# Embedding products moved into the add stages, gate weights loaded earlier, and Hyena's first-step rows sent from SBUF to SBUF

## The edit

There are five parts. (1) The products of `p` and `ple_w`, with the sums of their squares, are made in the add stages: TensorE makes a tile between transposes, ScalarE squares it and copies it, and it is stored to DRAM; the layer embedding loads it back and multiplies it by the norm's weights. (2) In the freed room half of the gate weights (first layer embedding), or all of them (the last), are loaded in the projection stage ahead. (3) `x_tm` is read back across the end of the expert stage: VectorE waits for it in the add stage. (4) In the last turn of the experts the up product comes after the down product of the block before, and the last down weights are issued ahead of the load of `x_tm`. (5) The rows of Hyena's first step are stored from SBUF into SBUF, regrouped, in two buffers of 4 MB by job; one of them is `x_tm`, whose contents are parked in DRAM meanwhile; the multipliers `xx` come in pieces through a ring of four.

```diff
 def add_and_norm(...):                       # TensorE
+                pe.wait_ge(p_loaded, 32)
+                product(0)
+                product(1)
                 for n in range(NT):
                     pe.wait_ge(centred, n + 1)
                     pe.wait_ge(kept, max(n - 1, 0))
                     for k in range(KD):
                         tr = pe.transpose(tp[:, n % 2, k, :], x_tm[:, n, k * P:(k + 1) * P], ident[:])
                     tr.then_inc(turned, 1)
+                    if n + 2 < NT:
+                        product(n + 2)
...
+                def product(n):
+                    if n >= 2:
+                        pe.wait_ge(raws, n - 1)
+                        pe.wait_ge(squares, n - 1)
+                    for h in range(H):
+                        for k in range(KP):
+                            mm = pe.matmul(ep[:, n % 2, h * BANK:(h + 1) * BANK], p[:, k, n * P:(n + 1) * P],
+                                           w[:, k, h * BANK:(h + 1) * BANK], start=(k == 0), stop=(k == KP - 1))
+                    mm.then_inc(es, 1)
...
+                def keep_product(n):         # ScalarE, after the eight rows of tile n
+                    act.wait_ge(es, n + 1)
+                    act.wait_ge(squares, n)
+                    act.activation(sq[:], ep[:, n % 2, :], ACT.Square, accum_out=emb.ss[:, n:n + 1]).then_inc(squares, 1)
+                    if n >= 2:
+                        act.wait_ge(raw_stored[n % 2], 16 * (n // 2))
+                    act.activation(raw[:, n % 2, :], ep[:, n % 2, :], ACT.Copy).then_inc(raws, 1)
...
+                sp.dma_start(p[:], emb.pT.rearrange("(k p) t -> p k t", p=P)).then_inc(p_loaded, 16)
+                sp.dma_start(w[:], emb.w.rearrange("(k p) f -> p k f", p=P)).then_inc(p_loaded, 16)
                 sp.dma_start(gains[:], by_row).then_inc(gains_loaded, 16)
+                for n in range(NT):
+                    sp.wait_ge(raws, n + 1)
+                    sp.sem_inc(turns, 1)
+                    sp.dma_start(emb.rows[n * P:(n + 1) * P], raw[:, n % 2, :]).then_inc(raw_stored[n % 2], 16)

 def expert_blocks(...):
                 next_down(TURNS - 2, None, 1, coming(TURNS - 2, None, 1))
+                next_down(TURNS - 1, None, 0, even)
                 sp.wait_ge(gates, 2 * TURNS)
                 sp.dma_start(x_tm[:], x_rows.rearrange("(n p) d -> p n d", p=P)).then_inc(x_back, 16)
-                next_down(TURNS - 1, None, 0, even)
-                sp.wait_ge(x_back, 16)
...
-                        hide(first, i, c)
+                        hide(first, i, c, slice(0, 2 if more else 1))
                         for part in range(2):
                             if more:
                                 turn_x(*following, part)
                             if c == 1 or first > 0:
                                 down(*before, part)
+                        if not more:
+                            hide(first, i, c, slice(1, 2))

 def hyena_spectra(...):
+                sp.dma_start(x_parked, x_tm[:]).then_inc(parked, 16)
...
-                    pe.wait_ge(group_loaded[i % 4], 32 * (i // 4) + 32)
+                    if u == 0:
+                        for c in range(4):
+                            pe.wait_ge(rows_stored[c], 16 * (q + 1) * (2 * N2 // 4))
...
-                                           gt[:, i % 4, gi, :], start=True, stop=True)
+                                           groups[q % 2][:, 2 * pr + gi, :], start=True, stop=True)
...
-                        act.dma_start(out_v[q, n, r], ro[:, k % 4, :]).then_inc(rows_stored[k % 4], 16)
+                        act.dma_start(groups[q % 2][n * IN_GROUP:(n + 1) * IN_GROUP, r * GROUPS // 2:(r + 1) * GROUPS // 2, :],
+                                      ro[:, k % 4, :]).then_inc(rows_stored[k % 4], 16)

 def hyena_convolve(...):
-                    for gi in range(2):
-                        sp.dma_start(gt[:, i % 4, gi, :], rows_in[q % HALVES, 2 * pr + gi]).then_inc(group_loaded[i % 4], 16)
...
+                    load_x(q, n)
...
+                sp.wait_ge(units, 3 * PAIRS)
+                sp.dma_start(x_tm[:], x_parked).then_inc(x_back, 16)
                 for n in range(N2):
                     load_last(len(JOBS) - 1, n)
+                sp.wait_ge(x_back, 16)
...
-                        act.dma_start(rows_out[q % HALVES, n, r], ro[:, k % 4, :]).then_inc(rows_stored[k % 4], 16)
+                        act.dma_start(groups[q % 2][n * IN_GROUP:(n + 1) * IN_GROUP, r * GROUPS // 2:(r + 1) * GROUPS // 2, :],
+                                      ro[:, k % 4, :]).then_inc(rows_stored[k % 4], 16)

 def layer_embedding(...):
-                pe.wait_ge(loaded, 48)
-                for n in range(NT):
-                    if n >= 2:
-                        pe.wait_ge(kept, n - 1)
-                        pe.wait_ge(squares, n - 1)
-                    for h in range(H):
-                        for k in range(KP):
-                            mm = pe.matmul(ep[:, n % 2, h * BANK:(h + 1) * BANK], p[:, k, n * P:(n + 1) * P],
-                                           w[:, k, h * BANK:(h + 1) * BANK], start=(k == 0), stop=(k == KP - 1))
-                    mm.then_inc(es, 1)
-                pe.wait_ge(g_loaded, 16)
+                pe.wait_ge(early.loaded, 16)
...
+                if rest is not None:
+                    sp.dma_start(rest[:], emb.gate.rearrange("(k p) f -> p k f", p=P)[:, early.chunks:]).then_inc(rest_loaded, 16)
+                sp.dma_start(nrm[:], emb.norm.rearrange("(a d) -> a d", a=1).to_broadcast([P, D])).then_inc(nrm_loaded, 16)
+                for u in range(both.units):
+                    sp.dma_start(e[:, 2 * u:2 * u + 2, :], emb.rows.rearrange("(n p) d -> p n d", p=P)[:, 2 * u:2 * u + 2]).then_inc(e_loaded[u], 16)
```

More of the change, by code:

```diff
@@ L841, in load, with __init__ @@
         sp.dma_start(self.got[:], self.w).then_inc(self.loaded, 16)
[L844 to L853, removed]
+class EmbeddingProducts:
+    def __init__(self, pT, ple_w, ple_norm, ple_gate, rows, ss):
+        self.pT, self.w, self.norm, self.gate, self.rows, self.ss = pT, ple_w, ple_norm, ple_gate, rows, ss
+class EarlyGate:
+    def __init__(self, s, products, chunks):
+        self.chunks, self.w = chunks, products.gate.rearrange("(k p) f -> p k f", p=P)[:, 0:chunks]
+        self.got = s.sb("g", [P, chunks, products.gate.shape[1]])
+        self.loaded = s.sem("g_loaded")
     def load(self, sp):
[L856 to L859, removed]
+        sp.dma_start(self.got[:], self.w).then_inc(self.loaded, 16)
 class TokenPairs:
@@ L1291, in add_and_norm @@
         tp = s.ps("tp", [P, 2, KD, P])
+        KP = emb.pT.shape[0] // P
+        p, w = s.sb("p", [P, KP, NT * P]), s.sb("w", [P, KP, D])
+        raw = s.sb("raw", [P, 2, D])
+        sq = s.sb("sq", [P, D])
+        ep = s.ps("ep", [P, 2, D])
+        p_loaded, es, squares, raws, turns = (s.sem(n) for n in ("p_loaded", "es", "squares", "raws", "turns"))
+        raw_stored = [s.sem(f"raw_stored{c}") for c in range(2)]
         arrived = [s.pool_sem(f"arrived{c}") for c in range(4)]
@@ L1298, in _ @@
             def _(sp):
+                sp.dma_start(p[:], emb.pT.rearrange("(k p) t -> p k t", p=P)).then_inc(p_loaded, 16)
+                sp.dma_start(w[:], emb.w.rearrange("(k p) f -> p k f", p=P)).then_inc(p_loaded, 16)
                 sp.dma_start(gains[:], by_row).then_inc(gains_loaded, 16)
+                for n in range(NT):
+                    sp.wait_ge(raws, n + 1)
+                    sp.sem_inc(turns, 1)
+                    sp.dma_start(emb.rows[n * P:(n + 1) * P], raw[:, n % 2, :]).then_inc(raw_stored[n % 2], 16)
+                for c in range(2):
+                    sp.wait_ge(raw_stored[c], 16 * (NT // 2))
             @block.gpsimd
@@ L1314, in _ @@
                 link(dve.memset(eps[:], 1e-5))
+                dve.wait_ge(x_back, 16)
                 def add(n):
@@ L1641, in _, with expert_blocks @@
                 make_tables()
-def expert_blocks(nc, name, tables, w_gate, w_up, w_down, ident, x_rows, x_tm, y_rows, early):
+def expert_blocks(nc, name, tables, w_gate, w_up, w_down, ident, x_rows, x_tm, y_rows, early, x_back):
     expert, fresh, place, token, weight = tables
@@ L1771, in turn_x, with hide @@
                     mm.then_inc(x_turned, 1)
-                def hide(first, i, c):
+                def hide(first, i, c, which=slice(0, 2)):
                     pe.wait_ge(x_kept, count(first, i, 4, 2 * c + 2))
-                    for ps, w, loaded, used, sem in ((g_ps, wg, gate_loaded, gated, gates), (u_ps, wu, up_loaded, h_made, ups)):
+                    for ps, w, loaded, used, sem in ((g_ps, wg, gate_loaded, gated, gates), (u_ps, wu, up_loaded, h_made, ups))[which]:
                         for b in lanes:
@@ L4231, in hyena_spectra @@
 def hyena_spectra(nc, hd, times, not_first, w_out, deltas, skip, transform,
-                  rows, spectra, edges):
+                  spectra, edges, x_tm, x_parked):
```

(99 more changed lines are left out.)

45 lines of the change are left out of this document (19 added, 26 removed).

## The computation

```python
# first block, end of each layer
x = layer_norm(ALPHA * x + moe(x, ...), ln_g[i, 1], ln_b[i, 1])

# second block, each layer
h = layer_norm_2(DEEPNORM_ALPHA * h + mix @ w_out[i], ln_g[i], ln_b[i])
e = rms_norm(p[i] @ ple_w[i], ple_norm[i])          # p[i]: 1024 x 256, ple_w[i]: 256 x 1024
h = h + jax.nn.sigmoid(h @ ple_gate[i]) * e

# Hyena mixer of the last layer
filt = hyena_filters(seq, ...)
z = x1 * (fft_long_conv(v, filt[:, 0]) + skip[0] * v)
y = x2 * (fft_long_conv(z, filt[:, 1]) + skip[1] * z)
```

## Baseline

| What | before |
|---|---|
| device time, median of 3 (lowest to highest) | 5694.63 us (5693.64 to 5703.66) |
| profiled execution, its time and its span | 5682.0 us, 5680.1 us |
| TensorE matmul busy | 4771.1 us (84%) |
| VectorE, ScalarE, GpSimd busy | 2423.2, 1223.0, 746.2 us |
| add stages (first gather to last row kept) | from 1289 and from 2664 us, some 53 us each |
| layer embeddings, first instruction | 4156 and 5542 us |
| Hyena: spectra, then convolution | 4733 to 5018, 5026 to 5392 us |

### One profiled run, no edit

The page is one execution under the profiler, slowest core; times in us unless marked ns, Lnnn a source line. Parts: engine busy times, 40 slices in busy tenths (PEclk is TensorE's granted clock), DMA queues, the critical chain, the costliest instruction groups (busy, mean ns, idle before and its releaser), DMA issues. The chain is left out here.

```text
span 5680.1 us, 92719 instructions
## 1 busy us (share of the span) xinstructions
PE 4771.1 (84%) x37753; PEld 2459.7 (43%) x37753; DVE 2423.2 (43%) x3868; ACT 1223.0 (22%) x2329; POOL 746.2 (13%) x566
## 2 busy tenths in 40 slices
PE   7998869886978577996889979996699998967799
PEld 5554423223467332322434368886344443312243
DVE  2434620006146671002633857776644532533343
ACT  1223201002212310101422312222221114411112
POOL 0000100002310230001220000000422332201101
PEclk9999979997989788997989989998899999988899
DMA  4111285673344537675222343333302224668621
GB/s 156 50 52 53 85 297 209 229 274 112 126 118 134 209 120 267 244 268 206 80 97 71 119 110 79 85 78 115 149 30 78 74 85 164 213 233 270 224 85 60
DMA packets 571461, 810.28 MB, mean 143 GB/s; under 512 B 150688, under 2 KB 324256, under 8 KB 570600
## 3 DMA queue, kind: packets, MB, share of 16 engines
q1 hardware_dynamic: 506936, 638.54, 34.1%
q0 software_dynamic: 26464, 95.43, 4.8%
q10 hardware_dynamic: 37712, 71.35, 3.4%
HBM read 1366.67 MB, written 199.82 MB: 276 GB/s over the span
## 5 line engine op out<-in xcount | busy, mean ns | idle before, releaser
L158 PE MATMUL ri_acc<-xT,ri_w 128*128 128x512 f32 (+1 forms) x576 | 255.3, 602 | 11.4 <-DMA ri_w<-in_even_w_in 11.4
L646 PE MATMUL na_acc<-xT,na_w 128*128 128x512 f32 x448 | 215.4, 628 | 14.7 <-ACT na_q L714 7.0
L158 PEld LDWEIGHTS ri_acc<-xT,ri_w 128*128 128x128 f32 (+1 forms) x576 | 109.4, 191 | 157.1 <-issue 145.5
L778 DVE SCALAR_TENSOR_TENSOR na_e<-na_s,na_bs 128x256 f32<-128x256 f32 (+1 forms) x96 | 47.1, 491 | 291.4 <-PE na_t L672 253.1
L213 PE MATMUL hi_acc<-hi_T,hi_S 128*128 128x512 f32 x384 | 170.0, 592 | 0.0
L1885 DVE TENSOR_TENSOR moe0e_hy<-moe0e_hy,moe0e_u_ps 128x512 f32<-128x512 f32 x20 | 13.8, 688 | 352.4 <-ACT moe0e_hy L1851 352.4
L1802 PE MATMUL moe0e_y_ps<-moe0w_wd,moe0e_hT 128*32 128x512 f32 x640 | 149.5, 610 | 16.7 <-DMA moe0w_wd<-in_exp_w_down 14.6
L1802 PE MATMUL moe1e_y_ps<-moe1w_wd,moe1e_hT 128*32 128x512 f32 x640 | 149.4, 610 | 14.7 <-DMA moe1w_wd<-in_exp_w_down 9.7
L1781 PE MATMUL moe0e_u_ps<-moe0x_up,moe0e_xb 128*32 128x512 f32 x320 | 144.6, 606 | 17.5 <-issue 8.8
L1885 DVE TENSOR_TENSOR moe1e_hy<-moe1e_hy,moe1e_u_ps 128x512 f32<-128x512 f32 x20 | 13.8, 688 | 340.9 <-ACT moe1e_hy L1851 327.8
L1781 PE MATMUL moe1e_g_ps<-x_tm,moe1e_xb 128*32 128x512 f32 x640 | 145.7, 609 | 7.9 <-DMA xT<-in_exp_w_gate 7.2
(11 more groups left out here) (866 smaller groups left out, 10344.8 us busy)
## 6 DMA issues: line engine op xcount, KB each, us to landing
x_tm<-in_exp_w_gate SPq DMA_DIRECT2D x80, 2048.0 KB
xT<-in_exp_w_gate SPq DMA_DIRECT2D x80, 2048.0 KB
moe1w_wu<-in_exp_w_up SPq DMA_DIRECT2D x80, 2048.0 KB
moe0w_wu<-in_exp_w_up SPq DMA_DIRECT2D x60, 2048.0 KB
moe0w_wd<-in_exp_w_down SPq DMA_DIRECT2D x40, 2048.0 KB
moe0e_wd<-in_exp_w_down SPq DMA_DIRECT2D x40, 2048.0 KB
moe1w_wd<-in_exp_w_down SPq DMA_DIRECT2D x40, 2048.0 KB
moe1e_wd<-in_exp_w_down SPq DMA_DIRECT2D x40, 2048.0 KB
```

Of the source, the lines that this page charges most:

```text
L158: mm = pe.matmul(self.acc[i % 2][0:n, h * BANK:(h + 1) * BANK], self.wbuf[i % 3][:, k, 0:n], self.rhs[:, k, h * BANK:(h + 1) * BANK], star ...
L646: mm = pe.matmul(acc[:, h * BANK:(h + 1) * BANK], wt[:, u, :], xT[:, u, h * BANK:(h + 1) * BANK], start=(u == 0), stop=(u == KD - 1))
L778: link(dve.scalar_tensor_tensor(out=e[:, b, live], in0=sp_[:, b, live], scalar=SCALE, in1=bss[j % 2][:, block, table, skipped * KC:(skippe ...
```

## A guess before measuring

TensorE was taken to bound the kernel, busy for most of the span. The terms 28 + 20 + 25 + 45 + 16 - 24 gave a gain of 110 us, so 5585 us was predicted, range 5535 to 5635.

## On the chip

Change in run time: +1.4%.

The changed kernel takes 5778.99 us in the median of 4 runs (5775.04 to 5785.67); the kernel before took 5699.15 us beside it (5693.64 to 5709.68, 4 runs). The ratio is 1.0142, interval 1.0128 to 1.0157: it is slower by 80 us, where a gain of 110 us was forecast. The profiled execution has a span of 5777.2 us against 5680.1 us.

The account below looks back on a forecast made before the run.

Parts of the forecast that it names:

- The add stages were charged 12 us each: Both add stages: first products at clock 0.50 delay first transposes, ScalarE gets about 2.2 us more per tile; 12 us lost each.
- Hyena was to gain 25 us in the spectra and 45 us in the convolution: Hyena's two stages: second-step waits of 27.7 and 60.1 us shrink with rows in SBUF; 25 and 45 us gained.
- the way to the other side: Hyena's stores into only 16 partitions might pace both stages, costing about 140 us, giving 5730 us; slower overall had chance 0.05.
- The embedding stages were to gain 20 and 28 us: Layer embeddings: product records of 30.5 and 30.4 us leave; first gains 20 us, still loading half the gate weights, last 28.
- The last expert turn was to gain 16 us in two stages: Expert stages: up product now precedes the last down product, which waited 12.01 us for weights; about 8 us gained per stage.

## Review

### Why the prediction was wrong

The forecast was 5585 us, 110 us less than before; the kernel became 80 us slower. **It was made slow by two things of about the same size: a ring of waits in the two add stages, 88 us, and Hyena's row stores into only 16 partitions each, 95 us.** Each figure is known to some 10 us. With ScalarE's order alone changed in the add stages the kernel took 5684.82 us, 0.9987 of the kernel before; with the row stores alone spread over 128 partitions it took 5672.47 us, 0.9975; the changed kernel stands at 1.0142. With both it took 5579.94 us, 0.9814, so the two add up. Against the kernel before, the loss shows in the add stages, 111.7 us (53.3 and 58.4), and less in Hyena, 29.9 us, because there the change gained as well. With all of Hyena as before the change the kernel was still 58 us slower than before.

The ring ran like this. TensorE's product for tile n+2 waited for ScalarE's copy of product n; ScalarE made that copy behind the eight rows of tile n, for which it needed the transposes of tile n; and the transposes of the next tile stood on TensorE behind the product. One tile thus took 11.6 us on average (10.9 to 12.5) instead of 5.04. With only ScalarE's copy and square moved ahead of the rows, same work, a tile took 5.03 us.

Point by point:

- *The add stages were charged 12 us each, for products at a low clock ahead of the first transposes and for 2.2 us more of ScalarE's work on each tile.* This step failed. It counted what each engine has to do and not in which order the engines wait for one another, and so it had no term for the ring, which cost 42.0 and 46.8 us (124.3 and 133.6 us with it, 82.3 and 86.8 us with it opened). Without the ring the stages still took 11.3 and 11.6 us more than the 71.0 and 75.2 us of before. That this is so near the charge of 12 is luck. ScalarE's added work cost nothing on a tile (5.03 us against 5.04), and the first products held the first transposes up by 0.0 and 1.2 us. The time went where the charge did not look: VectorE had its first tile ready 9.5 and 9.0 us later after the last expert product than before. In the trace the load of `x_tm`, moved to the end of the expert stage, runs beside the stores of the last expert rows, and VectorE waits 11.63 us for one of their buffers; then the first gathers land after 8.1 us in place of 5.1, with the loads of `p` and `ple_w` just ahead of them. That these loads are the cause is argued from the trace; no run moves them.
- *Hyena was to gain 25 us in the spectra and 45 us in the convolution, since rows land in SBUF.* This step failed too. It gained 7.0 and lost 36.9. The sum had no term for the store itself. A store went into 16 partitions, and there 256 KB took about 2.27 us, 115 GB/s, with the DMA engines busy all the time and 260 ns to a packet, where it was 75 ns into DRAM. With the stores spread over 128 partitions a packet took 76 ns and the spectra gained 20 and the convolution 47 us, so the waits taken away had been priced well. That narrow stores could pace both stages was named as the way to the other side, at 140 us more and 5730 us in all, with a chance of 0.05 for any slower kernel. It is what happened, at a smaller price: 95 us between the two kinds of store.
- *The embedding stages were to gain 20 and 28 us.* They gained 21.6 and 26.2. The products had been on the path, and what was hidden behind them (column sums, the second half of the gate weights in the first of the two) came out as small as forecast.
- *The last expert turn was to gain 16 us in two stages.* It gained 13.3: 2.9 in the first and 10.4 in the second. In the first, the waits for down weights fell from 14.6 us, 12.01 of them at the last product, to 2.7 us, but TensorE was busy 5.3 us longer over the stage (437.5 us against 432.2) and smaller waits grew; why, no run tells. In all five traces of kernels with this part of the change the first stage took 464.3 to 468.6 us and the second 444.6 to 446.0 us, against 469.5 and 455.2 before.

With the ring opened and the stores spread, the kernel was 106 us faster than the kernel before, where 110 had been forecast. So the sum is near what the change can give once the two missing terms are gone, in part by luck in the add stages. But that kernel leaves out the regrouping of the rows. A kernel that regroups them and stores them as fast was not run, and what part of the 106 us it would keep is not shown.

The page "SBUF — State Buffer" of the Trainium skill, section "Door 1: The DMA port swizzle", says that the bandwidth of a DMA depends on how many of SBUF's 16 ports its partitions reach, that partitions 0 to 15 reach four of them, and that it measured 104 GB/s for such a transfer of 1 MiB, with about 109 GB/s as the limit. The trace comes near: 256 KB in 2.27 us is 115 GB/s, some 6% above that limit, with stores into more than one set of 16 partitions under way; where the two differ, the measurement decides. By that limit the sixteen stores of a job, 4 MB, take an estimated 38 us. In the first job of the convolution 44 us passed from the first issue (5115.3) to TensorE's start on the rows (5159.5). It was 25 us when the rows went into DRAM and came back (5028.5 to 5053.9), and 25 us with the stores spread over 128 partitions (5089.4 to 5114.3).

### What to carry to other kernels

Before work is put into the idle time of an engine, follow one tile through all the engines' queues: a copy that frees a buffer for the next product belongs ahead of work that waits for something queued behind that product. Idle time shows room, not that the order lets it be used. Price a store by the partitions it lands in, not only by its bytes: regrouping on the SBUF side put every store into 16 partitions, and a packet took 260 ns where it took 75 ns into DRAM and 76 ns into 128 partitions. And when a sum comes out near a measured time, check its terms one by one: here a charge of 12 us met 11.3 us that had other causes.

### What the runs showed that was not expected

- Two consecutive row stores of Hyena's first step went into different sets of 16 partitions when the tile changed, with up to four in flight, and still the rate stayed at one in 2.2 to 2.4 us. The Trainium skill's page "SBUF — State Buffer", section "Can I just issue two DMAs to hit both halves?", says that two DMAs at a time do not add their ports; this stretch agrees.
- With copy and square ahead of the rows, square, copy, eight rows and a root fitted into 5.03 us on ScalarE, where adding up their separate durations had given 6.3 us. Instructions that wait for nothing overlap at their ends here: a square starts at 1317.73 and is listed with 1.01 us, yet its accumulator is read from 1318.63 and the copy starts at 1318.72; and eight rows take 2.90 us together, where a single one is listed with 0.49 us in the median.
- A wait of 4.90 us on TensorE in each tile of the add stages went with a lower clock: the same eight records of one product took 3.70 us without the wait and 5.1 to 6.7 us with it, at a mean granted clock of 0.93 and 0.80.
